# One score product per level for both directions, key logarithm inside the decay, gate projections behind the levels

## The diff under test

Both directions of a level are computed by one product: the query side holds forward decay for the second half and backward decay for the first, the key side the reverse, and one mask holds both blocks. The key is no longer a factor: its logarithm is subtracted from the cumulated decay once (`kg = cum - kg`), so the exponential of the key side yields the weighted key. There are 8 steps instead of 15. The gate units move behind the last level, and the squares of queries and keys become two large operations.

```diff
@@ level_masks
-    m = np.zeros((P, 2, LEVELS, P), np.float32)
+    m = np.zeros((P, LEVELS, P), np.float32)
...
-        fwd = same & ~second[:, None] & second[None, :]
-        m[:, 0, lv] = fwd
-        m[:, 1, lv] = fwd.T
-    return m.reshape(P, 2 * LEVELS * P)
+        m[:, lv] = same & (second[:, None] != second[None, :])
+    return m.reshape(P, LEVELS * P)
@@ plan_loads, sections
-                 "ada10", "ada11", "gz", "bq", "bkv"]
+                 "ada10", "ada11", "bq", "bkv", "gz"]
...
-            return [("gz", tiles_of(L)), ("bq", tiles_of(L)), ("bkv", list(range(NT)))]
+            return [("bq", tiles_of(L)), ("bkv", list(range(NT)))]
@@ areas of SBUF
+        kk = [area(48, 56).rearrange("p (h t) -> p h t", h=HEADS), area(72, 80).rearrange("p (h t) -> p h t", h=HEADS)]
         wlv = [area(56, 64).rearrange("p (h t) -> p h t", h=HEADS), area(64, 72).rearrange("p (h t) -> p h t", h=HEADS)]
+        lvk = [wlv[0], area(72, 80).rearrange("p (h t) -> p h t", h=HEADS)]
+        lvq = [wlv[1], area(92, 100).rearrange("p (h t) -> p h t", h=HEADS)]
@@ level_bank: the last level of layer 0 no longer uses the other banks
-            return NT if j == 2 * LEVELS - 1 else 0
+            return 0
@@ schedule
-            steps = [("step", j) for j in range(1 + 2 * LEVELS)]
+            steps = [("step", j) for j in range(1 + LEVELS)]
@@ tensor engine
                 def level_scores(j):
                     pe.wait_ge(*level_ready.at(L, j + 1))
+                    if j:
+                        pe.wait_ge(*level_exp.at(L, 2 * j))
...
-                            ins = mm(ps[:, t + level_bank(L, j), tk(hd)], w[:, hd, tk(t)],
-                                     (w if j else qf)[:, hd, tk(t)], True, True)
+                            ins = mm(ps[:, t + level_bank(L, j), tk(hd)], lvk[j % 2][:, hd, tk(t)],
+                                     (lvq[j % 2] if j else qf)[:, hd, tk(t)], True, True)
...
                         level_scores(what[1])
+                for t in tiles:
+                    natural_unit("gz", t)
...
-                pe.wait_ge(*state_operands_ready.at(L, 2))
+                pe.wait_ge(*state_exp.at(L, 2))
@@ scalar engine
+                    if L == 0 and d == 0:
+                        act.wait_ge(y_cleared, 16)
                     for m in range(HEADS):
-                        ins = act.activation(kg[d][:, m, :], kg[d][:, m, :], ACT.Exp,
+                        ins = act.activation(kk[d][:, m, :], kg[d][:, m, :], ACT.Exp,
...
-                    elif what[1] < 2 * LEVELS:
+                    elif what[1] < LEVELS:
                         j = what[1] + 1
-                        act.wait_ge(*level_gap.at(L, j))
-                        w = wlv[j % 2][:, :, q0:TOKENS]
-                        act.activation(w, w, ACT.Exp).then_inc(level_exp.sem, 1)
+                        for m, w in enumerate((lvq[j % 2], lvk[j % 2])):
+                            act.wait_ge(*level_gap.at(L, 2 * j - 1 + m))
+                            w = w[:, :, q0:TOKENS]
+                            act.activation(w, w, ACT.Exp).then_inc(level_exp.sem, 1)
+                act.wait_ge(*level_scored.at(L, 1 + LEVELS))
+                act.wait_ge(*projection_evacuated.at(L, g))
+                act.activation(sqk, bkv[:, :, 0:P], ACT.Square)
+                act.activation(sqq[:, tiles[0]:NT, :], bq[:, tiles[0]:NT, :], ACT.Square).then_inc(qk_squared.sem, 1)
                 for d in range(2):
                     act.wait_ge(*state_gap.at(L, d + 1))
-                    act.activation(wlv[d], wlv[d], ACT.Exp)
+                    act.activation(kg[d], kg[d], ACT.Exp).then_inc(state_exp.sem, 1)
...
+                for t in tiles:
+                    unit("gz", t)
+                act.wait_ge(*qk_ready.at(L, 1))
@@ vector engine
+                    dve.wait_ge(*decay_scanned.at(L, d + 1))
+                    dve.wait_ge(*key_ready.at(L, d + 1))
+                    if L:
+                        for m in range(HEADS):
+                            n = d * HEADS + m
+                            ins = dve.scalar_tensor_tensor(kg[d][:, m, :], cum[d][:, m, :], lbac[:, 1, n:n + 1],
+                                                           kg[d][:, m, :], ALU.subtract, ALU.subtract)
+                        link(ins)
+                    else:
+                        link(dve.tensor_tensor(kg[d], cum[d], kg[d], ALU.subtract))
...
                 def gap(j):
...
-                    if d == 0:
-                        dve.tensor_tensor(w[:, 0], ref, b[:, 0], ALU.subtract)
-                        ins = dve.tensor_tensor(w[:, 1], b[:, 1], ref, ALU.subtract)
...
+                    dve.tensor_tensor(q_[:, 0], bb[:, 0], rb_, ALU.subtract)
+                    dve.tensor_tensor(q_[:, 1], bf[:, 1], rf, ALU.subtract).then_inc(level_gap.sem, 1)
+                    dve.tensor_tensor(k_[:, 0], rf, halves(kg[0], half)[:, 0], ALU.subtract)
+                    dve.tensor_tensor(k_[:, 1], rb_, halves(kg[1], half)[:, 1], ALU.subtract).then_inc(level_gap.sem, 1)
                 def weigh(j):
...
-                    dve.tensor_tensor(w[:, d], w[:, d], k[:, d], ALU.mult)
-                    dve.tensor_tensor(w[:, 1 - d], w[:, 1 - d], q[:, 1 - d], ALU.mult).then_inc(level_ready.sem, 1)
+                    w = lvq[j % 2][:, :, q0:TOKENS]
+                    dve.wait_ge(*level_exp.at(L, 2 * j - 1))
+                    dve.tensor_tensor(w, w, qf[:, :, q0:TOKENS], ALU.mult).then_inc(level_ready.sem, 1)
...
                 for d in range(2):
...
-                    dve.tensor_tensor(wlv[d].rearrange("p h (t n) -> p (h t) n", n=P), ref, b,
-                                      ALU.subtract).then_inc(state_gap.sem, 1)
+                    k_ = kg[d].rearrange("p h (t n) -> p (h t) n", n=P)
+                    dve.tensor_tensor(k_, ref, k_, ALU.subtract).then_inc(state_gap.sem, 1)
...
-                for d in range(2):
-                    dve.wait_ge(*state_exp.at(L, d + 1))
-                    dve.tensor_tensor(kg[d], kg[d], wlv[d], ALU.mult).then_inc(state_operands_ready.sem, 1)
```

More of the change, by code:

```diff
@@ L138, in plan_loads @@
         order = ["ada0", "ada1", "ada2", "ada3", "ff", "ada4", "ada5", "fb", "ada6", "ada7", "q", "ada8", "ada9", "i",
-                 "ada10", "ada11", "gz", "bq", "bkv"]
+                 "ada10", "ada11", "bq", "bkv", "gz"]
     else:
-        order = ["ff", "fb", "q", "i", "gz", "bq", "bkv"]
+        order = ["ff", "fb", "q", "i", "bq", "bkv", "gz"]
     names = [(n, i % MIX_SLOTS) for i, n in enumerate(order)]
@@ L193, in program @@
         cst = sb("cst", [P, C_N])
-        msk = sb("msk", [P, 2, LEVELS, P], U8)
+        msk = sb("msk", [P, LEVELS, P], U8)
         stat = sb("stat", [P, 5, 4, NT])
@@ L216, in program @@
         zeros = area(48, 52)
-        masks_in = area(56, 63)
+        masks_in = area(56, 56 + LEVELS * P / KB)
+        kk = [area(48, 56).rearrange("p (h t) -> p h t", h=HEADS), area(72, 80).rearrange("p (h t) -> p h t", h=HEADS)]
         wlv = [area(56, 64).rearrange("p (h t) -> p h t", h=HEADS), area(64, 72).rearrange("p (h t) -> p h t", h=HEADS)]
+        lvk = [wlv[0], area(72, 80).rearrange("p (h t) -> p h t", h=HEADS)]
+        lvq = [wlv[1], area(92, 100).rearrange("p (h t) -> p h t", h=HEADS)]
         states = area(56, 68).rearrange("p (i h n) -> p i h n", i=6, h=HEADS)
@@ L310, in program @@
             bound_log_ready=0, decay_scanned=2, key_ready=2, level_gap=2 * LEVELS, level_exp=2 * LEVELS,
-            level_ready=1 + 2 * LEVELS, level_scored=1 + 2 * LEVELS, level_kept=1 + 2 * LEVELS, state_gap=2,
-            state_exp=2, state_operands_ready=4, keys_turned=6, keys_copied=6, state_summed=6, state_kept=6,
+            level_ready=1 + LEVELS, level_scored=1 + LEVELS, level_kept=1 + LEVELS, state_gap=2,
+            state_exp=2, state_decay=2, state_operands_ready=2, keys_turned=6, keys_copied=6, state_summed=6, state_kept=6,
             head_gate_ready=1, mix_done=NT, mix_squares=1, mix_mean=1, mix_root=1, mix_ready=NT, mix_turned=NT,
-            mix_copied=NT, qk_mean=1, qk_root=1, qk_ready=1, qk_turned=1 + NT,
+            mix_copied=NT, qk_squared=1, qk_mean=1, qk_root=1, qk_ready=1, qk_turned=1 + NT,
             qk_copied=1 + NT, scores_done=NT * GROUP, scores_max=NT * GROUP, probs_ready=NT * GROUP,
@@ L335, in program @@
             "level_kept", "state_gap", "state_exp", "state_operands_ready"))
+        state_decay = signal["state_decay"]
         keys_turned, keys_copied, state_summed, state_kept = (signal[n] for n in (
@@ L347, in program @@
             "probs_ready", "probs_turned", "probs_copied", "attended"))
-        attn_ready, merge_gate_done = signal["attn_ready"], signal["merge_gate_done"]
+        attn_ready, merge_gate_done, qk_squared = (signal[n] for n in ("attn_ready", "merge_gate_done", "qk_squared"))
         merge_sigmoid, branch_done, merged, residual_done = (signal[n] for n in (
@@ L399, in release @@
```

(79 more changed lines are left out.)

## The computation

```python
q = silu(qz) * 128 ** -0.5
k = (1 - lb) * sigmoid(-zf)
logf = logaddexp(log(lb), log1p(-lb) + log_sigmoid(zf))
b = cumsum(logf)                                  # within a chunk
scores[t, s] = sum_k q[t, k] * k[s, k] * exp(b[t, k] - b[s, k])   # s <= t
o = scores @ v + (q * exp(b)) @ state
state = exp(b_last) * state + (k * exp(b_last - b)).T @ v
out = rmsnorm(o_forward + o_backward) * gain * silu(gz)
```

## The kernel as it stood

| what | value |
|---|---|
| median time | 2279.23 us |
| the profiled execution: its time, its span | 2273.72 us, 2271.8 us |
| busy: PE, DVE, ACT | 1806.1, 584.7, 382.2 us |
| layer 0, 196.3 to 276.6 us: PE, DVE, ACT busy | 80.28, 54.24, 18.25 us |
| layer 0, 276.6 to 343.3 us: PE, DVE, ACT busy | 47.68, 50.06, 16.17 us |
| layer 0, 343.3 to 370.8 us: PE, DVE, ACT busy | 4.40, 27.19, 12.43 us |
| layer 1, 1425.0 to 1479.6 us: PE, DVE, ACT busy | 54.60, 31.34, 14.19 us |
| layer 1, 1479.6 to 1507.1 us: PE, DVE, ACT busy | 15.52, 25.67, 7.25 us |
| layer 1, 1507.1 to 1538.9 us: PE, DVE, ACT busy | 11.41, 27.37, 12.61 us |

### Its profile

The page is one execution under the profiler, slowest core; times in us unless marked ns, Lnnn a source line. Parts: engine busy times, 40 slices in busy tenths (PEclk is TensorE's granted clock), DMA queues, the critical chain, the costliest instruction groups (busy, mean ns, idle before and its releaser), DMA issues.

```text
span 2271.8 us, 22791 instructions
## 1 busy us (share of the span) xinstructions
PE 1806.1 (79%) x8934; PEld 899.7 (40%) x8934; DVE 584.7 (26%) x1060; ACT 382.2 (17%) x628; POOL 134.8 (6%) x229
## 2 busy tenths in 40 slices
PE   2999973799998778778877489946995888888884
PEld 1445663444446323223332145634863222222221
DVE  1305677410124300001010333584114000000002
ACT  1322225420001000000000235235101000000001
POOL 1000000000001100000000100000001000000000
PEclk8999997799998899899999789979996999999997
DMA  8953210033067999999999821310633999999993
GB/s 308 285 183 135 74 38 19 1 126 108 0 221 280 365 407 413 408 410 414 411 412 414 308 81 56 112 37 19 216 129 126 409 420 419 418 414 418 417 415 155
DMA packets 117089, 568.17 MB, mean 250 GB/s; under 512 B 14720, under 2 KB 17024, under 8 KB 84256
## 3 DMA queue, kind: packets, MB, share of 16 engines
q1 hardware_dynamic: 95040, 517.27, 57.5%
q0 software_dynamic: 13504, 36.33, 5.1%
q10 hardware_dynamic: 8480, 13.64, 1.6%
HBM read 552.42 MB, written 21.07 MB: 252 GB/s over the span
## 4 chain that ended last, share of the span: by engine, by line
PE 51%; DMA 31%; DVE 11%; ACT 3%; issue 2%; SPq 1%; POOL 0%; DVEq 0%; POOLq 0%; ACTq 0%
PE ps L566 49%; DMA ring<-in_w_up 29%; PE ps L741 1%; DVE scr L1311 1%; DVE mxs L1420 1%; DMA ring<-in_w_ada 1%; DVE scr L1430 1%; DVE scr L1209 1%; DVE scr L1211 1%; SPq L538 1%; DVE scr L1290 0%; DMA scr<-expert_outputs,scr 0%; DVE scr L1378 0%; DVE scr L1334 0%; DVE scr L1622 0%
## 5 line engine op out<-in xcount | busy, mean ns | idle before, releaser
L566 PE MATMUL ps<-ring,scr 128*32 128x512 f32 (+2 forms) x2240 | 593.1, 650 | 135.4 <-DMA ring<-in_w_up 132.3
L566 PE MATMUL ps<-scr 128*128 128x128 f32 (+6 forms) x2408 | 415.8, 443 | 79.3 <-DVE scr L1595 38.3
L566 PEld LDWEIGHTS ps<-ring,scr 128*32 128x32 f32 (+2 forms) x2240 | 188.1, 140 | 535.4 <-issue 475.9
L566 PE MATMUL ps<-xT,ring 128*128 128x512 f32 (+1 forms) x896 | 325.8, 521 | 6.8 <-ACT scr L985 4.6
L566 PEld LDWEIGHTS ps<-scr 128*128 128x128 f32 (+3 forms) x2408 | 212.6, 164 | 239.7 <-issue 175.7
L1591 DVE TENSOR_TENSOR scr<-scr,ps 128x256 f32<-128x256 f32 x64 | 27.0, 422 | 884.9 <-ACT scr L1116 884.9
L566 PEld LDWEIGHTS ps<-xT,ring 128*128 128x128 f32 x896 | 171.8, 192 | 153.0 <-issue 141.5
L566 PE MATMUL ps<-ring,xT 128*128 128x512 f32 (+1 forms) x448 | 168.6, 532 | 2.9 <-DVE scr L1221 2.9
L1116 ACT ACTIVATE scr<-ps 128x256 f32<-128x256 f32 x64 | 24.5, 383 | 651.5 <-PE ps L566 651.5
L566 PEld LDWEIGHTS ps<-ring,xT 128*128 128x128 f32 x448 | 83.7, 190 | 76.6 <-issue 70.5
L1120 ACT COPY scr<-ps 128x512 f32<-128x512 f32 x64 | 37.4, 585 | 349.2 <-PE ps L566 349.2
(11 more groups left out here) (225 smaller groups left out, 1095.5 us busy)
## 6 DMA issues: line engine op xcount, KB each, us to landing
scr<-in_w_down SPq DMA_DIRECT2D x64, 2048.0 KB, 23.0
ring<-in_w_gate SPq DMA_DIRECT2D x64, 2048.0 KB, 18.1
ring<-in_w_up SPq DMA_DIRECT2D x64, 2048.0 KB, 23.0
ring<-in_w_ada SPq DMA_DIRECT2D x24, 2048.0 KB, 12.9
ring<-in_w_in SPq DMA_DIRECT2D x20, 2048.0 KB, 9.2
scr<-mod_rows POOLq DMA_DIRECT2D x24, 512.0 KB, 5.9
ring<-in_w_out SPq DMA_DIRECT2D x4, 2048.0 KB, 11.6
expert_outputs<-scr ACTq DMA_DIRECT2D x64, 128.0 KB, 8.3
```

Of the source, the lines that this page charges most:

```text
L566: return pe.matmul(o, a, b, start=first, stop=last)
```

## Timing with the edit

Run time went down by 4.0%.

The changed kernel takes 2185.09 us (median of 4 runs, 2183.69 to 2188.86) against 2278.55 us for the kernel before (4 runs, 2274.97 to 2279.44): a ratio of 0.9595, with a 95% interval of 0.9579 to 0.9612, or 93 us less.

A forecast was written before the change was run, and what follows sets the result against it. The prediction took the kernel as bound by TensorE while projection units remain, then by a VectorE and TensorE loop per level. Savings of 57 + 34 + 5 = 96 us gave 2183 us, range 2166 to 2206 us.

The forecast's parts named there:

- 57 us in layer 0: Layer 0 levels, from the first unit at 196 us: they end near 286 us instead of 343.3 us, 57 us saved.
- 34 us in layer 1: Layer 1 levels: from first products at 1431.9 us they end near 1473 us against 1507.1 us, 34 us saved.
- 5 us more behind layer 1's levels: Layer 1's shorter tail, whose key turns no longer wait for VectorE, gives about 5 us more.
- Turns of layer 0 with a wide unit: Layer 0: unit and products, 10.8 us, nearly fit inside the 11.3 us loop; ScalarE may stretch four turns to 11.8 us.
- 4.9 + 2.5 + 3.8, with hand-offs 11.3 us: Layer 0 loop of one step after the change: VectorE subtractions, keeping and TensorE products, 11.3 us with hand-offs.
- without a gap while units remain: Kernel before, beside the levels: TensorE runs gapless while projection units remain; in layer 0 a unit takes 7.03 us, products 3.8 us.
- shared one set of banks: Kernel before, once units have run out: all levels share one set of PSUM banks, so they follow each other every 8.8 us.
- The tail of layer 0: Stretch of 27.5 us before: loses 4.4 us of VectorE work, but gate units keep it near 28 us, giving nothing.
- two turns with wide units at 8.7 us, four with narrow ones at 5.3 us and two steps of 5 us: Layer 1 levels after the change: these turns, then two steps at the VectorE rate, end near 1473 us.
- The subtraction that puts the key's logarithm into the decay: Key folding, 2.3 us per direction, sits before TensorE's wait for the levels.

## Looking back

### Why the prediction was right, and which term was off

The prediction's claim was that the levels, each a whole turn of a loop, set the pace, and that 8 turns instead of 15 save 57 us in layer 0 and 34 us in layer 1, with 5 us more behind layer 1's levels: 96 us in all, 2183 us. Measured were 93 us and 2185.09 us. A turn is the time from one step's products to the next's. The mixer stretches named below run from the first projection unit beside the levels in layer 0, and from where TensorE resumes the projections in layer 1, to the merge projections; in sum they shrank by 89.6 us, 6.4 us less than forecast. That the whole time came within 3 us is in part luck: about 4 of the 93 us lie outside these stretches, where no change was forecast, and the end of this section says what is known of them.

**The main cause is the number of steps.** The kernel before with the backward levels left out, 8 steps at the old cost a step, has mixer stretches shorter by 51.2 us in layer 0 and 26.2 us in layer 1, 77.4 us of the change's 89.6 us (50.2 + 39.4). The changed kernel with its levels done twice is slower again by about 130 us: 93.1 us in layer 0's stretch, 31.3 us in layer 1's, or 13.3 and 4.5 us a step.

**The dearer steps and the other two parts.** A step of the change has four subtractions instead of two, and a second exponential. With the key multiplied in again on VectorE, the stretches grow by 20.7 us; with the gate units put back ahead of the levels, by 9.5 us. Moved alone in the kernel before, the gates give 11 us. The parts are not a sum: each was measured with the others there or not there, and no run has the dearer steps without the other two parts, so that these two parts pay for the dearer steps is concluded and not shown.

**Turns of layer 0 with a wide unit** (512 columns) were forecast at 11.3 to 11.8 us; they took 11.1 and 11.5 us.

**The step that missed: 57 us in layer 0.** The levels ended at 295.54 us, not at 286: 47.7 us earlier than before, or 50.6 us when counted from the first unit, which itself began 2.84 us later. The term was "4.9 + 2.5 + 3.8, with hand-offs 11.3 us" for turns with a narrow unit (256 columns), 4.9 us of subtractions, 2.5 us of keeping (the masked copy out of PSUM) and 3.8 us of products. Its VectorE part held, but the products did not take 3.8 us. TensorE idles 3.83 us in such a turn, and behind that the products took 5.44, 5.44 and 6.43 us, at a granted clock of 0.79 over the stretch, that is, partly at 1.2 GHz in place of 2.4: 5.9 us more for the three. With spare products in the idle stretch they took 3.73 us at a granted clock of 1.00, which shows the cause. The Trainium skill, "TensorE: Matmul & The Clock Gate", section "HAM oscillation — how this bites in real kernels", describes a loop in which TensorE's wait for a transfer sends the clock down in every turn, so that the next turn's products start slowly; the trace agrees for a wait for VectorE, by the three rows just named. The profile of before had a sign of it, in the turns with narrow units:

```profile
286.73 5.44 PE L566 MATMUL ps<-scr 128*128 128x128 f32 x32 [3.17 <-DVE scr L1311]
292.00 3.62 PE L566 MATMUL ps<-ring,xT 128*128 128x256 f32 x16
297.17 3.81 PE L566 MATMUL ps<-scr 128*128 128x128 f32 x32 [1.55 <-DVE scr L1311]
...
323.60 9.65 PE L566 MATMUL ps<-scr 128*128 128x128 f32 x64 [5.01 <-DVE scr L1311]
```

These rows also correct two readings. TensorE does not run without a gap while units remain: from 276.6 us on narrow units still ran beside the levels of layer 0, and it idled 1.5 us and more in each turn. And not all levels of layer 0 shared one set of banks: the last but one wrote into the projections' set and followed the one ahead of it without a wait, which is why they make one row of 64. Neither changes the forecast, which starts from the measured end at 343.3 us.

A smaller part of the miss: VectorE waited 5.0 us for the modulation rows to be stored to memory, because the new query area of the first level overlaps them in SBUF. It cost TensorE the 2.02 us of idling before the first level's products:

```profile
206.41 1.23 DVE L1306 TENSOR_TENSOR scr<-scr 128x1024 f32<-128x1024 f32 x1 [4.98 <-DMA mod_rows<-scr]
```

**The tail of layer 0**, between the levels and the state sums, was to stay near 28 us, since the gate units fill the time that VectorE gives up. It took 28.7 us (324.23 - 295.54), VectorE idle for the last 5.5 us of it, and the chain runs through the gate units.

**Layer 1** was forecast at 34 us for the levels and 5 us behind them. The forecast's terms, two turns with wide units at 8.7 us, four with narrow ones at 5.3 us and two steps of 5 us, give its 1473 us from the start of the first wide unit at 1425.0 us; added from the first products at 1431.9 us, which the prediction names as the start, they would give 1480.5 us. The stretch shrank by 39.4 us: 35.6 us up to the end of the levels (126.2 to 90.6 us), 3.8 us behind it (90.2 to 86.4 us). From the first products to the end of the levels it is 75.2 us before and 40.7 us after, 34.5 us. The subtraction that puts the key's logarithm into the decay, ahead of the first products, delayed nothing: these came 49.9 us after the projections resumed, against 51.0 us before, where the first 64 rows of projections took 16.81 us against 15.74.

**Why the profiles differ by 85 us and the medians by 93.** The profiled execution of before was a quick one, 2273.72 us against runs of 2274.97 to 2279.44. In it the first unit beside the levels began at 196.32 us, and 59.8 us passed in layer 1 between the first projections and their resumption (1380.91 - 1321.07). In the seven other profiles, of the changed kernel and of the experiments, these are 198.4 to 199.7 us and 61.4 to 62.1 us, about 5 us together. In layer 0 the first unit took 7.13 us in the profile of before and 8.81 to 8.83 us in the seven others. The changed kernel's profile was in turn the slowest of its four runs. That the ordinary runs of before also have these 5 us is an inference from the seven other profiles, and not shown.

### What to carry to other kernels

Where a stage is a loop of small steps through several engines, price the turn and count the turns: a step that does twice the work is worth it when it removes a turn and its waits, here 8 turns of 11 to 13 us in place of turns of 8.8 to 10.4 us. Work that overlaps such a loop can also keep TensorE's clock up; when it is moved away from the loop, price the products left behind at the lower clock. When a variant changes numbers that steer routing, compare stretches that hold no routed work, since the whole time then has other work in it.

### What the runs showed of the hardware

Within one loop of layer 0, products of 32 trace rows took 3.81 us after idle stretches of 0.4 to 2.2 us, in every profile that has such stretches. After stretches of 3.04 to 7.28 us they took 5.30 to 6.52 us, with one exception in the kernel before (3.84 us after 3.60), and after 2.72 us they took 3.81 us in one kernel and 5.30 in another. In layer 1 with the levels done twice, 16 rows took 2.05 us behind an idle stretch of 2.71 us in one turn and 3.29 us behind the same stretch in the next, and later 3.63 us behind 2.11 us and 3.78 us behind 1.52 us. The first unit of layer 0 took 7.13 us in one profile and 8.81 to 8.83 us in seven, each time behind 2.91 us of idling. The idle time just before a row does not tell its length by itself.

Taking the four gate units (27.6 us) out of TensorE's loop in the kernel before raised the sum by which products exceeded 3.81 us from about 3.9 to 12.6 us, and layer 0 became 6.1 us slower, though TensorE had less to do in the loop. About 1.7 us of that stands in the first unit, which ran ahead of the levels, and an estimated 4 us in a step that had to wait for its banks; turns shortened by the absent units work against all three. With the gate units beside the steps of the changed kernel, none of its products in layer 0 took over 3.81 us.
